# Paged attention: the tail products, the weights and the value sums of a sample one slot later in the loop over pages

**Profiler page.** How to read it: one execution, slowest core, us unless ns; L and a number is a source line. 1 busy time by engine, 2 the same in 40 slices (tenths; PEclk the granted TensorE clock), 3 DMA queues, 4 the chain that set the end, 5 groups by cost and what they waited for, 6 DMA issues and landing times.

```text
span 1934.8 us, 32034 instructions
## 1 busy us (share of the span) xinstructions
PE 1744.6 (90%) x13877; PEld 1563.9 (81%) x13877; DVE 1015.7 (52%) x1343; ACT 661.4 (34%) x648; POOL 57.3 (3%) x153
## 2 busy tenths in 40 slices
PE   5988989997777868977995999999999999999997
PEld 3866878886655646646993999999999999999996
DVE  2334444444566423534446566656556566565566
ACT  3333131214643441113323443333333333333344
POOL 3000000000000000010000100000000000000000
PEclk9989999999788975688998999999999999999999
DMA  9777787987378970066871445445454545545441
GB/s 343 255 253 252 274 309 248 341 311 263 117 253 304 380 255 1 20 231 212 279 270 44 153 155 172 161 166 169 159 174 154 174 157 170 163 165 169 158 153 67
DMA packets 183079, 389.52 MB, mean 201 GB/s; under 512 B 7636, under 2 KB 16068, under 8 KB 182642
## 3 DMA queue, kind: packets, MB, share of 16 engines
q1 hardware_dynamic: 179488, 375.68, 56.3%
q0 software_dynamic: 2752, 9.24, 1.3%
q10 hardware_dynamic: 698, 2.55, 0.4%
HBM read 377.03 MB, written 10.41 MB: 200 GB/s over the span
## 4 chain that ended last, share of the span: by engine, by line
PE 81%; DVE 7%; DMA 4%; ACT 4%; issue 3%; SPq 0%; ACTq 0%; DVEq 0%
PE ps L781 14%; PE ps L780 14%; PE ps L782 14%; PE ps L761 6%; PE ps L762 6%; PE ps L763 6%; PE ps L741 4%; PE ps L702 4%; DMA raw<-in_w_in_dram 2%; PE ps L958 1%; PE ps L1104 1%; PE ps L991 1%; PE ps L1095 1%; DVE wlo L1675 1%; PE ps L713 1%
## 5 line engine op out<-in xcount | busy, mean ns | idle before, releaser
L1675 DVE TENSOR_TENSOR wlo<-raw,whi 128x2048 fp32r<-128x2048 f32 x145 | 330.8, 2289 | 215.1 <-ACT whi L1354 213.5
L780 PE MATMUL ps<-h2hi,whi 128*128 128x288 f32 x1408 | 416.9, 296 | 12.3 <-DVE wlo L1675 12.3
L1354 ACT ACTIVATE whi<-raw 128x2048 fp32r<-128x2048 f32 x144 | 275.7, 1916 | 422.8 <-PE ps L782 371.7
L781 PE MATMUL ps<-h2lo,whi 128*128 128x288 f32 x1408 | 417.4, 296 | 0.0
L782 PE MATMUL ps<-h2hi,wlo 128*128 128x288 f32 x1408 | 417.1, 296 | 0.0
L780 PEld LDWEIGHTS ps<-h2hi,whi 128*128 128x128 f32 x1408 | 267.9, 190 | 12.9 <-issue 11.9
L781 PEld LDWEIGHTS ps<-h2lo,whi 128*128 128x128 f32 x1408 | 264.8, 188 | 0.0
L782 PEld LDWEIGHTS ps<-h2hi,wlo 128*128 128x128 f32 x1408 | 264.8, 188 | 0.0
L761 PE MATMUL ps<-hhi,whi_in 128*128 128x288 f32 x704 | 209.6, 298 | 7.9 <-DVE wlo L1675 7.9
L762 PE MATMUL ps<-hlo,whi_in 128*128 128x288 f32 x704 | 209.0, 297 | 0.0
L763 PE MATMUL ps<-hhi,wlo 128*128 128x288 f32 x704 | 208.9, 297 | 0.0
(11 more groups left out here) (426 smaller groups left out, 2423.8 us busy)
## 6 DMA issues: line engine op xcount, KB each, us to landing
raw<-in_w_ffn_in_dram SPq DMA_DIRECT2D x88, 1024.0 KB, 5.0
raw<-in_w_ada_dram SPq DMA_DIRECT2D x85, 1024.0 KB, 8.5
raw<-in_w_in_dram SPq DMA_DIRECT2D x44, 1024.0 KB, 5.3
raw<-in_w_ffn_out_dram SPq DMA_DIRECT2D x44, 1024.0 KB, 5.0
kring<-in_cache_k_dram SPq DMA_DIRECT2D x64, 512.0 KB, 6.7
vring<-in_cache_v_dram SPq DMA_DIRECT2D x64, 512.0 KB, 6.0
raw<-in_w_out_dram SPq DMA_DIRECT2D x13, 1024.0 KB, 7.6
araw<-in_w_ada_dram SPq DMA_DIRECT2D x8, 1024.0 KB, 18.4
```

Source lines behind the costliest of these rows:

```text
L780: mm(o, high[:, q, cols], xh, start=(first and q == 0), stop=False)
L781: mm(o, high[:, q, cols], xl, start=False, stop=False)
L1354: fn(high_of(g), landed_at(u), ACT.Copy).then_inc(hi_ready, 1)
L1675: tt(low_of(u), landed_at(u), high_of(g).bitcast(F32), SUB).then_inc(lo_ready, 1)
```

**Starting point.**

| what | value |
|---|---|
| median of 3 runs | 1940.61 us (1940.59 to 1948.87) |
| profiled execution: its own time | 1936.9 us |
| profiled execution: span in the trace | 1934.8 us |
| PE, DVE, ACT busy over the span | 90%, 52%, 34% |
| first and last transposition of a key page starts | 459.2, 691.2 us |
| first and last value sum starts | 532.1, 716.7 us |
| start of the tail products of samples 0 to 7 in the chain of waits | 524.03, 556.50, 587.61, 614.53, 636.79, 659.16, 681.36, 700.12 us |

**Computes.**

```python
def sb_block(q, qpos, k, v, kpos, bias):
    z = jnp.einsum('bhqd,bhkd->bhqk', q, k, preferred_element_type=jnp.float32) * (ATT_HEAD_DIM ** -0.5)
    z = z + bias.astype(jnp.float32)[None, :, None, None]
    mask = (kpos[None, :] < qpos[:, None])[None, None]
    log_1m = jnp.where(mask, jax.nn.log_sigmoid(-z), 0.0)
    tail = lax.cumsum(log_1m, axis=3, reverse=True) - log_1m
    w = jnp.where(mask, jnp.exp(jax.nn.log_sigmoid(z) + tail), 0.0)
    return jnp.einsum('bhqk,bhkd->bhqd', w.astype(v.dtype), v)
...
        k_past = cache_k[l][page_table].reshape(n_seq, past, ATT_HEADS, ATT_HEAD_DIM)
        v_past = cache_v[l][page_table].reshape(n_seq, past, ATT_HEADS, ATT_HEAD_DIM)
```

**Modification.** The tail products of a sample, the DVE subtraction behind them, the weights and the transposed sums each go one slot later, and with LAG so do the value sums and the loads of value pages. The order among these steps of one sample stays; the transpositions, the scores and the copies of keys keep their slots. The loop has one slot more.

```diff
-        LAG = 12
+        LAG = 13
         LAST_SLOT = NPAGES + LAG + 2
...
-                if n % NPG == 3 and 11 <= n < NPAGES + 11:
-                    tails((n - 11) // NPG)
+                if n % NPG == 4 and 12 <= n < NPAGES + 12:
+                    tails((n - 12) // NPG)
                 if LAG <= n < NPAGES + LAG:
                     page_sum(n - LAG)
-                if n % NPG == 4 and 20 <= n:
-                    sums_T((n - 20) // NPG)
+                if n % NPG == 5 and 21 <= n:
+                    sums_T((n - 21) // NPG)
...
-                if n % NPG == 4 and LAG <= n < NPAGES + LAG:
+                if n % NPG == 5 and LAG <= n < NPAGES + LAG:
                     weights((n - LAG) // NPG)
-                if n % NPG == 4 and 20 <= n:
-                    rows_of_sums((n - 20) // NPG)
+                if n % NPG == 5 and 21 <= n:
+                    rows_of_sums((n - 21) // NPG)
...
-                if n % NPG == 3 and 11 <= n < NPAGES + 11:
-                    log_weights((n - 11) // NPG)
-                if n % NPG == 5 and 21 <= n:
-                    summed((n - 21) // NPG)
+                if n % NPG == 4 and 12 <= n < NPAGES + 12:
+                    log_weights((n - 12) // NPG)
+                if n % NPG == 6 and 22 <= n:
+                    summed((n - 22) // NPG)
```

**Effect.** Run time went down by 0.57%.

The changed kernel takes 1936.58 us (median of 20 runs, 1932.23 to 1943.06), the kernel before 1947.34 us (median of 20 runs, 1940.59 to 1955.67): ratio 0.9943, 95% interval 0.993 to 0.9956, some 11 us less. Two of the three runs of before that stand ahead of the prediction are the lowest of these 20. The profiled execution of the changed kernel took 1932.23 us, its span 1929.9 us.

What follows compares the result with a forecast made beforehand. It took transfers as the bound from about 610 us on, and the chain with PE's wait in samples 1 to 3. Terms of 4, 1 and 0 us made 5 us less: 1935.5 us, range 1927 to 1942.

Steps and rivals of the forecast that it cites:

- One value sum and one transposition go into the wait: Page loop, samples 1 to 3: PE does 1.04 and 1.97 us of work inside its wait; 4 us gained in all.
- The scores, now ahead of the tails, need DVE's key copy: Page loop: scores ahead of the tails wait for DVE's key copy of slot 19, so PE resumes about 1 us later.
- In the late samples the transfers set the pace and the rings hide the wait: From about 610 us on, full DMA engines set 22.2 to 22.4 us a sample; smoother transfers gain 1 us.
- The larger gain is possible if PE keeps its full clock in samples 1 to 3: Samples 1 to 3: about 24 us exceeds 22.3 us a sample; half of it gained would give 1928 us.
- The additional slot at the end costs nothing: End of the page loop: the additional slot falls into the last sample's wait, order there unchanged; 0 us.
- It could lose 2 us a sample: First value sum in each of 8 samples waits about 2 us, giving 1952 us; slower by over 0.5% had chance 0.08.
- the class that was given 0.25: Whole kernel: the changed kernel is faster than the one before by over 0.5%, chance 0.25.

**Why the forecast time came close and its sum still failed.**

The main cause of the measured 11 us is TensorE's idle time and the clock that it costs. In the order before, PE stands ahead of a sample's tail products; the granted clock then falls from 2.4 to 1.2 GHz, and the tails, a value sum, a transposition and the scores behind the wait run slower (a transposition takes 1.97 us instead of 1.09). With unread products put into that wait alone, the order untouched, the kernel took 1935.54 us, ratio 0.9937 (0.9915 to 0.996); the change itself gives 0.9943 (0.993 to 0.9956). The change reaches the same by putting real work where PE stood.

Both parts can be read from the whole loop over pages, from its first key transposition to its end (length, busy time of PE, PEld, DVE, ACT and POOL, granted clock, DMA share, GB/s). Two traces of the kernel before:

```profile
459.19:718.53 259.34, 199.48 (x2771) 150.87 (x2770) 136.01 (x304) 118.00 (x184) 3.57 (x12) 0.86 0.74 268
461.72:727.05 265.33, 205.87 (x2771) 154.10 (x2770) 136.10 (x304) 118.11 (x184) 3.56 (x12) 0.83 0.72 262
```

and two of the changed kernel:

```profile
463.92:715.35 251.43, 195.94 (x2771) 148.77 (x2770) 135.67 (x304) 115.94 (x182) 3.55 (x12) 0.87 0.74 273
461.89:713.18 251.29, 197.05 (x2771) 148.46 (x2770) 135.87 (x304) 115.83 (x182) 3.55 (x12) 0.87 0.75 277
```

The 2771 PE instructions are the same. In the mean their busy time falls by 6.2 us, as the granted clock is higher (0.87 in both traces, against 0.86 and 0.83), and the time that PE stands, length less busy time, by 4.8 us.

Where in the loop the time went (two traces each of before and of the changed kernel, one of the kernel with added products; each mark is a difference of two starts in one trace; the scores of a sample are made in two groups of four pages, and the second one's start is the mark):

| up to | before, two traces | changed, two traces | before with added products |
|---|---|---|---|
| second scores of sample 3 | 144.7, 145.6 | 138.8, 141.2 | 140.8 |
| second scores of sample 6 | 213.1, 218.6 | 204.7, 204.7 | 206.3 |
| end of the loop | 259.3, 265.3 | 251.4, 251.3 | 251.7 |

By the means of these traces the change gains 5.1 us up to the first mark (145.1 less 140.0), 6.0 us more up to the second (70.7 us between the marks against 64.7), nothing behind it: 11.0 us in all, as much as the medians differ. The spans of these four traces differ by only 6.3 us in the mean, as the program outside the loop, where the edit changes nothing, took 1675.4 and 1677.5 us before and 1678.5 and 1683.9 us after. Why is open; with the other edits of the loop it took 1678.2 to 1687.8 us.

Point by point:

- *One value sum and one transposition go into the wait, about 2 us net in each of samples 1 to 3, 4 us in all.* Right in direction, and 5.1 us came, but in part by another way. Up to the second scores of sample 3 PE stood 2.5 us less (38.2 and 38.6 us before, 36.0 and 35.8 after): this is the term. Its busy time fell by as much (106.5 and 106.9 us before, 102.8 and 105.4 after); 0.6 to 1.0 us of that is a value sum that now comes behind the mark, the rest goes with the clock, 0.83 and 0.82 before, 0.85 and 0.83 after. The wait was not removed, as forecast: 12.2 us came back as a wait for ACT's key copy, which stands behind ACT's exponentials and logarithms.
- *The scores, now ahead of the tails, need DVE's key copy, so PE resumes about 1 us later.* Right: in sample 2 of the changed kernel the sums over later pages ended at 589.05 us and the scores started at 590.21.
- *In the late samples the transfers set the pace and the rings hide the wait; 1 us there.* This is the step that failed, and the term was 6.0 us. A full DMA (share 1.01, 392 GB/s) and 22.2 to 22.4 us a sample were read as the bound; in the second trace of the same kernel before these samples took 23.8 us. With the value loads cut to half the order before took ratio 1.0003, so nothing was bound by transfers there; the changed order with the same cut took 0.9916, with samples of 20.34 us. What held the late samples before was PE at a clock that fell in most of them: from the second scores of sample 3 to those of sample 6 PE was busy 58.9 and 64.9 us before and 57.6 and 56.0 us after, with the same work, and stood only 1 us less.
- *The larger gain is possible if PE keeps its full clock in samples 1 to 3.* The mechanism was named but put into the wrong samples: in samples 1 to 3 the clock hardly rose, as said above. It was kept in the late ones: in samples 5 and 6 it was 1.00 in both traces of the changed kernel, 1.00 and 0.92, then 0.86 twice, in the two of before; in sample 4 it was 0.93 and 1.00 against 0.93 and 0.87.
- *The additional slot at the end costs nothing.* Right: from the second scores of sample 6 to the end 46.3 and 46.7 us before, 46.7 and 46.5 us after, where this stretch holds one value sum more.
- *It could lose 2 us a sample if the first value sum waits for log, exponential and copied sums.* Not in the change (2.4 us of such waits in all), but each half of it does lose so: with the value side alone later PE waited 9.7 us for the copied sums and the kernel took ratio 1.0043 (1.0023 to 1.0062); with the tail products alone later 9.3 us and 1.0006 (0.999 to 1.0022). The two moves pay only together.

That the forecast of 1935.5 us lay 1 us from the measured median was luck: it was counted down from 1940.61 us, the median of three runs, and 20 runs give 1947.34, so that a base 6.7 us too low and a gain 6 us too small (5 us forecast, 11 measured) made up for each other. A time within 0.5% of before was given the chance 0.67; the gain was 0.57%, in the class that was given 0.25.

How the clock falls is seen best in a late sample of the second trace of before (PE; start, duration, what the idle time before it ended on):

```profile
664.01 1.09 PE L702 MATMUL ps<-ident,kring 128*128 128x128 f32 x8 [1.51 <-DMA kring<-in_cache_k_dram]
665.61 0.75 PE L973 MATMUL ps<-dsp,later 128*128 128x256 f32 x2 [0.50 <-DVE later_pages L1984]
666.15 0.95 PE L974 MATMUL ps<-later_pages,ones 128*128 128x224 f32 x2
667.03 1.22 PE L976 MATMUL ps<-sp_new,ones 32*128 32x256 f32 x2
668.18 1.04 PE L991 MATMUL ps<-vring,dw 128*4 128x128 f32 x16
669.15 1.97 PE L702 MATMUL ps<-ident,kring 128*128 128x128 f32 x8
671.05 0.43 PE L958 MATMUL ps<-kt_a,qmask 128*32 128x128 f32 x2
```

A transposition at full clock takes 1.09 us. Two stops, 1.51 us for a key page and 0.50 us for the sums over later pages, stand close together, and from the middle of the tails on everything is slow: the granted clock is 1.00 up to 666.1 us and 0.50 from 666.2 to 672.9, and the next transposition takes 1.97 us. The same place in the second trace of the changed kernel:

```profile
655.41 1.09 PE L702 MATMUL ps<-ident,kring 128*128 128x128 f32 x8 [0.66 <-DMA kring<-in_cache_k_dram]
656.50 0.30 PE L958 MATMUL ps<-kt_a,qmask 128*32 128x128 f32 x2
...
658.38 0.70 PE L973 MATMUL ps<-dsp,later 128*128 128x256 f32 x2
...
660.56 1.09 PE L702 MATMUL ps<-ident,kring 128*128 128x128 f32 x8
```

The scores follow the stop for the key page at once, the sums are ready when the tails come, and the clock holds. The Trainium skill, "TensorE: Matmul & The Clock Gate", "HAM oscillation — how this bites in real kernels", describes this pattern: waits for data between short bursts of products drop the clock again in each round. These traces agree that stops bring the clock down (a transposition of 1.97 us behind them, 1.09 us without), but the stops here, 1.51 and 0.50 us, are shorter than the waits of its example, and not every sample was hit: sample 5 of the first trace of before kept 1.00.

One caution in reading such windows: PE's busy time rises when the clock falls. In the two traces of before, PE was busy 18.77 us of 22.09 at clock 1.00 and 21.48 us of 23.84 at 0.86, for the same work. By the Trainium skill, "Perfetto Trace Analysis", "Identifying the Most-Contended Engine", the busy share of products is no good measure of how near TensorE is to its limit; the two windows agree, as the one with the larger share, 90% against 85%, is the slower.

Not settled: what the change would gain in the early samples, where it gave 5.1 us, if the clock there had been full as well. With the added products the clock rose there too (0.95 and 1.00 in samples 2 and 3, against 0.85 and 0.82 in the first trace of before), and that alone gave 4.3 us up to the first mark (145.1 less 140.8); useful work and full clock together were not tried.

**What to carry to other kernels.**

Price a wait on TensorE with the work behind it: where the granted clock falls, the tails, transpositions and scores behind the wait take longer (a transposition 1.97 us instead of 1.09), and in the trace above the two longest stops ahead of the fall were 1.51 us for a transfer and 0.50 us for DVE. A DMA share of 1.0 does not prove that transfers set the pace; look at the clock of the same window, and cut the bytes to see. When a chain of steps is moved, move what follows it by the same distance: here one half alone lost 0.4% and the other gained nothing, because a consumer came too close to its producer.

**What the runs showed of the hardware that was not expected.**

- The same program differs between executions by the granted clock: the loop took 259.3 and 265.3 us in two traces of the kernel before, PE being busy 199.5 and 205.9 us with the same instructions at mean clocks of 0.86 and 0.83. Over 17 runs of it the time went from 1936.29 us (mean clock 0.934 over the whole kernel) to 1958.89 us (0.927). The changed order, 1932.23 to 1943.06 us over 20 runs against 1940.59 to 1955.67 for before beside it, and the order before with added products, 1929.60 to 1939.62 us over 12 runs, vary less.
- The loop over pages can move more than the 392 GB/s that looked full: a late sample of the changed kernel took 20.35 us for 8.4 MB, 412 GB/s, with 407 GB/s in its window.
- 48 product instructions of 128x128 in float32 took 5.52 us at full clock, 0.115 us each.
